# A decoder trunk on eight cores: one common schedule of items with dense products between the attention's units, and masks, rotations and transposes on other engines

**Profile.** One profiled execution on the slowest core, in us unless ns is written; L12 is line 12 of the kernel. 1 busy time (PEld: TensorE's weight loads), 2 busy tenths in 40 slices (PEclk: granted clock), 3 DMA queues, 4 the chain that ended last, 5 costly groups with the idle time before them and its releaser, 6 DMA issues.

```text
span 4782.2 us, 71043 instructions; the slowest of 8 cores (4773.0 to 4782.2 us)
## 1 busy us (share of the span) xinstructions
PE 4351.1 (91%) x24288; PEld 2103.2 (44%) x24288; DVE 2150.4 (45%) x3450; ACT 1671.1 (35%) x2673; POOL 321.5 (7%) x612
## 2 busy tenths in 40 slices
PE   6988989999998898999979889899999988989998
PEld 2544444444354443444425444444444544434443
DVE  6644425334554434544546344254345544244444
ACT  3256343111336534211242663431122364342112
POOL 0000010000000010000100001000000000100000
PEclk9977999999998899999979779999999878999999
DMA  4200333223220042222452003322233101422224
GB/s 107 45 5 1 49 49 45 39 39 49 38 43 1 12 65 42 39 40 40 85 127 45 3 1 59 49 39 40 38 48 49 27 1 19 68 39 34 40 38 110
DMA packets 108482, 204.45 MB, mean 43 GB/s; under 512 B 12144, under 2 KB 12272, under 8 KB 107632
## 3 DMA queue, kind: packets, MB, share of 16 engines
q0 software_dynamic: 87552, 159.42, 22.6%
q1 hardware_dynamic: 20592, 40.49, 2.9%
HBM read 342.47 MB, written 16.78 MB: 75 GB/s over the span
## 4 chain that ended last, share of the span: by engine, by line
PE 81%; DVE 7%; ACT 6%; issue 4%; SPq 1%; DMA 1%; DVEq 0%; ACTq 0%; POOLq 0%
PE pp L275 55%; PE pp L388 6%; PE pp L356 5%; PE pp L333 5%; PE pp L285 2%; PE pp L310 2%; ACT E L605 2%; PE pp L359 2%; ACT bA L512 1%; ACT E L643 1%; PE pp L446 1%; SPq L217 1%; PE pp L458 1%; DVE bX L696 1%; DVE Ost L837 1%
## 5 line engine op out<-in xcount | busy, mean ns | idle before, releaser
L275 PE MATMUL pp<-bX,wb 128*128 128x512 bf16 x8192 | 1815.7, 381 | 34.4 <-ACT U L555 14.2
L275 PEld LDWEIGHTS pp<-bX,wb 128*128 128x128 bf16 x8192 | 800.4, 98 | 1008.2 <-issue 65.3
L275 PE MATMUL pp<-bA,wb 128*128 128x512 bf16 x4096 | 892.2, 380 | 10.1 <-DVE hT L704 8.4
L704 DVE TENSOR_TENSOR hT<-pp,hT 128x512 f32<-128x512 f32 x768 | 523.8, 690 | 675.1 <-PE pp L275 674.2
L661 ACT ACTIVATE tF<-pp 128x512 f32<-128x512 f32 x512 | 305.7, 597 | 1221.0 <-PE pp L275 1220.2
L605 ACT ACTIVATE E<-pp 128x1024 bf16<-128x1024 f32 (+3 forms) x640 | 561.1, 894 | 348.4 <-PE pp L388 330.6
L275 PEld LDWEIGHTS pp<-bA,wb 128*128 128x128 bf16 x4096 | 401.0, 98 | 498.0 <-issue 18.9
L246 POOL DMA_DIRECT2D wb<-wst x608 | 321.3, 529 | 4426.5 <-PE pp L275 4021.0
L909 DVE TENSOR_TENSOR bA<-tF 128x512 bf16<-128x512 f32 x512 | 353.7, 692 | 526.2 <-ACT tF L661 526.2
L388 PE MATMUL pp<-bV,E 128*128 128x129 bf16 x4352 | 433.3, 251 | 53.7 <-DVE Ost L839 52.1
L356 PE MATMUL pp<-bA 64*128 64x512 bf16 (+3 forms) x1280 | 359.4, 416 | 109.4 <-ACT E L605 94.0
(11 more groups left out here) (103 smaller groups left out, 2421.5 us busy)
## 6 DMA issues: line engine op xcount, KB each, us to landing
wb<-wst POOLq DMA_DIRECT2D x608, 256.0 KB, 3.8
hT<-xT SPq DMA_DIRECT2D x64, 256.0 KB, 12.2
outT<-hT SPq DMA_DIRECT2D x64, 256.0 KB, 3.5
U<-memT SPq DMA_DIRECT2D x4, 1024.0 KB, 5.6
tI<-pos SPq DMA_DIRECT2D x8, 256.0 KB, 3.7
U<-lamg SPq DMA_DIRECT2D x1, 384.0 KB, 5.1
U<-consts SPq DMA_DIRECT2D x1, 192.0 KB, 7.4
cst<-consts SPq DMA_DIRECT2D x1, 48.0 KB, 1.8
```

Source lines behind the costliest of these rows:

```text
L275: mm = t_.matmul(ps[b][:, 0:width], lhsT=w[:, k, :], rhs=rhs(k, t), start=(k == 0), stop=(k == KC - 1))
L704: v.tensor_tensor(out=hcol(ci, t), in0=ps[b], in1=hcol(ci, t), op=ALU.add).then_inc(*added.at(name + (ci, t)))
```

**Timings so far.**

| | before |
|---|---|
| median of 3 | 4784.46 us (4781.58 to 5282.41) |
| the profiled execution's own time | 4783.19 us |
| its span | 4782.2 us, mean granted clock 0.935 |
| PE busy | 4351.1 us (91%) |
| DVE, ACT, POOL busy | 2150.4, 1671.1, 321.5 us |
| chain of waits | PE 81%, DVE 7%, ACT 6%, issue 4% |
| exponential of attention, L605 | 561.1 us in 640, mean 894 ns |
| transposes on TensorE, L366 | 30.9 us in 256 |

**Reference program.**

```python
for l in range(2):                                   # D_MODEL 1024, SEQ 2048, 256 memory tokens
    proj = rms_norm(h, g) @ w_in[l]                  # 1024 -> 3072: q, k, v (4 heads x 2 x 64; v 4 x 128), 3 conv parts
    q, k = rotary(q), rotary(k)                      # first 16 of each 64 channels
    # differential attention, causal: two softmaxes per head, w = p0 - lam * p1
    o = rms_norm(w @ v, subln_g, eps=1e-5) * (1 - lambda_init)
    u = c_gate * hc                                  # short gated convolution, 3 taps over time
    conv = b_gate * (cw[0]*u[t-2] + cw[1]*u[t-1] + cw[2]*u[t])
    h = h + concat(o, conv) @ w_mix_out[l]
    xn = rms_norm(h, g2); kv = rms_norm(mem, gm) @ w_xkv[l]          # cross-attention, 4 heads x 256
    h = h + (softmax(((xn @ w_xq[l]) @ k.T) / 16) @ v) @ w_xo[l]
    h = h + square(relu(rms_norm(h, g3) @ w_ff1[l])) @ w_ff2[l]      # 1024 -> 4096 -> 1024
return rms_norm(h, final_g)
```

**Patch.** A function `schedule` makes one list of items, which all five engines walk through in the same order. What differs from before:

- Attention is cut into 144 units, taken in pairs (72 slots); two short diagonal parts share a unit. In each slot one dense product of 8 matmuls (q and k of the coming head, convolution parts, output product of the first two tiles) stands between the values of the two units. Exponentials have 4 buffers instead of 2.
- The causal mask is put on by GpSimd (`affine_select`) after the exponential; the rotation is a `stream_shuffle` and bf16 products on VectorE; the finished block is transposed by a DMA.
- Cross-attention has the products `wqk` (keys with the transposed query weights, in place of q of all positions) and `vwo` (values with the output weights, in place of the output product).
- Each norm's squares, sum and scaling are done by tile among other products; the next sequence's first tile is loaded and normed ahead.
- Six weight buffers; the last feed-forward chunks lie in `bC`.

```diff
+    for hh in range(4):
+        for qc in range(NT):
+            q = TC * qc
+            block = [(hh, qc, [(j, 0, q, TC)], TC) for j in range(4 * qc + 1)]
+            block.append((hh, qc, [(4 * qc + 1, 0, q + 128, 384), (4 * qc + 3, 384, q + 384, 128)], TC))
+            block.append((hh, qc, [(4 * qc + 2, 0, q + 256, 256)], 256))
...
+            for slot in range(n_slot):
+                u = 2 * slot
...
+                    p.add("scores", s, l, u + 2)
+                    p.add("scores", s, l, u + 3)
...
+                    p.add("values", s, l, u)
+                    if LAST[u]:
+                        block_end(slot, u)
+                        background(slot, 0.5)
+                    filler(slot)
+                    p.add("values", s, l, u + 1)
...
-                            if diag:
-                                mm = t_.matmul(ps[b][:, 0:128], lhsT=identb[:], rhs=maskneg[:], start=False, stop=True)
...
+                            m = p.affine_select(out=e[:, :, off:off + 128], in_=e[:, :, off:off + 128], pattern=[[0, 2], [1, 128]],
+                                                compare_op=ALU.is_ge, fill=0.0, base=0, channel_multiplier=-1)
...
-                        t_.matmul(ps[b], lhsT=permb[:], rhs=E[n % 2][:, 0:TC], start=True, stop=True) \
...
+                    step(v.stream_shuffle(out=Eq.bitcast(F32)[:, 2, :], in_=Eq.bitcast(F32)[:, n % 2, :], mask=TURN))
...
-                            mm = t_.transpose(ps7b[:, a * 128:(a + 1) * 128], obw[:, a * 128:(a + 1) * 128], identb[:])
...
+                    q.dma_start_transpose(out=bA[:, b[2], cols(b[3])].rearrange("p (a q) -> p a q", q=128),
+                                          in_=obw[:, block_no(b) % 2, :]).then_inc(*turned[block_no(b) % 2].at(b))
...
+                elif kind == "wqk":
...
+                            mm = t_.matmul(out[:, d * MEM:(d + 1) * MEM], lhsT=wt[:, 2 * i + d, :], rhs=keysT(2 * hh + dc), start=(dc == 0), stop=(dc == 1))
...
+                elif kind == "vwo":
...
+                        mm = t_.matmul(out, lhsT=valsT(2 * hh + dc)[:, mt * 128:(mt + 1) * 128], rhs=wt[:, 4 * hf:4 * hf + 4, :],
+                                       start=(dc == 0), stop=(dc == 1))
...
+                elif kind == "x_scores":
...
+                        for k in range(KC):
+                            c0 = k * 1024 + hh * MEM + mt * 128
+                            mm = t_.matmul(outs[mt], lhsT=wqkF[:, c0:c0 + 128], rhs=bX[:, k, cols(t)], start=(k == 0), stop=(k == KC - 1))
...
+                elif kind == "x_out":
...
+                    for hh in range(4):
...
+                        for mt in range(2):
+                            c0 = (2 * hh + mt) * 1024 + c * 128
+                            mm = t_.matmul(out, lhsT=bCf[:, c0:c0 + 128], rhs=Xw(t, hh)[:, mt * TC:(mt + 1) * TC],
+                                           start=(hh == 0 and mt == 0), stop=(hh == 3 and mt == 1))
```

More of the change, by code:

```diff
@@ new lines, with __init__, add, ring @@
+FIRST = [u == 0 or UNITS[u][:2] != UNITS[u - 1][:2] for u in range(len(UNITS))]
+LAST = [u + 1 == len(UNITS) or UNITS[u][:2] != UNITS[u + 1][:2] for u in range(len(UNITS))]
+class Plan:
+    def __init__(self):
+        self.items, self.bank, self.chunks, self.live, self.freed_at = [], 0, [], {}, {}
+        self.rows, self.relus = 0, 0
+    def add(self, *item):
+        self.items.append(item)
+    def ring(self, lo=0, hi=8):
+        b = max(lo, self.bank) if self.bank < hi else lo
+        self.bank = b + 1
+        return b
+    def weight(self, c, last):
+        if c not in self.live:
+            self.live[c] = len(self.chunks)
+            self.chunks.append(c)
+            assert len(self.live) <= NSLOT
+            assert len(self.chunks) <= NSLOT or len(self.chunks) - 1 - NSLOT in self.freed_at
+        g = self.live[c]
+        if last:
+            self.freed_at[g] = len(self.items)
+            del self.live[c]
+        return g, last
@@ new lines, in schedule, with squares, total, normal @@
+def schedule():
+    p = Plan()
+    spread = {}
+    def squares(name):
+        p.add("squares", name)
+    def total(name, lo=0, hi=8):
+        p.rows += 1
+        spread[name] = p.rows % 2
+        p.add("total", name, p.ring(lo, hi), p.rows % 2)
+    def normal(name, ks):
+        for k in ks:
+            p.add("normal", name, k, spread[name])
+    def gemm(kind, key, c, last, lo=0, hi=8, bank=None):
+        g = p.weight(c, last)
+        p.add(kind, key, p.ring(lo, hi) if bank is None else bank, g)
@@ L72, in chunk_order @@
     for s in range(NSEQ):
         for l in range(DEPTH):
[L74 to L104, removed]
@@ L107 @@
[L107 to L117, removed]
+            base = l * NCH
+            nm = lambda what, t: (s, l, what, t)
+            if s == 0 and l == 0:
+                p.add("setup")
+                p.add("angles", 0, 0)
+                squares(nm("mix", 0))
+                p.add("angles", 0, 1)
+            first = s == 0 and l == 0
+            p.add("ones", s, l)
@@ new lines, in schedule @@
+            n_rot = 0
+            owed = []
+            for t in range(NT):
+                if first:
+                    total(nm("mix", t))
+                    normal(nm("mix", t), range(KC))
+                    if t + 1 < NT:
+                        squares(nm("mix", t + 1))
+                    if t < 2:
+                        p.add("angles", 0, t + 2)
+                elif t == 1:
+                    if l == 0:
+                        total((s - 1, DEPTH - 1, "fin", 3))
+                        normal((s - 1, DEPTH - 1, "fin", 3), range(KC))
+                        squares(nm("mix", 1))
+                        total(nm("mix", 1))
+                        normal(nm("mix", 1), range(KC))
+                    else:
+                        total(nm("mix", 3))
+                elif t > 1 and l == 0:
+                    squares(nm("mix", t))
+                    total(nm("mix", t))
+                    normal(nm("mix", t), range(KC))
+                for hh in range(4):
+                    gemm("v", (s, l, hh, t), base + W_V + hh, t == NT - 1)
+                    if l and t == 0 and hh < 2:
+                        normal(nm("mix", 2), range(4 + 2 * hh, 6 + 2 * hh))
+                    if l and t in (1, 2) and hh in (1, 3):
+                        k = 4 * (t - 1) + hh - 1
+                        normal(nm("mix", 3), range(k, k + 2))
+                for which in range(2):
+                    gemm("qk", (s, l, 0, which, t, n_rot), base + W_QK + which, t == NT - 1)
+                    if owed:
+                        p.add("rope", *owed.pop(0))
+                    owed.append((s, l, 0, which, t, n_rot))
+                    n_rot += 1
@@ new lines, in conv @@
+            def conv(cc, t, part):
+                return "conv_" + part, (s, l, cc, t), base + W_CONV + 3 * cc + "huc".index(part), t == NT - 1
+            for t in range(NT):
+                for part in "huc":
+                    if part == "c":
+                        p.add("taps", (s, l, 0, t))
+                    gemm(*conv(0, t, part))
+                    if owed:
+                        p.add("rope", *owed.pop(0))
+            fill = []
+            convs = [conv(cc, t, part) for cc in range(1, 4) for t in range(NT) for part in "huc"]
@@ new lines, in schedule @@
+            for hh in range(1, 4):
+                fill += [("qk", (s, l, hh, which, t, n_rot + 8 * (hh - 1) + 4 * which + t), base + W_QK + 2 * hh + which, t == NT - 1)
+                         for which in range(2) for t in range(NT)]
+                fill += convs[:10]
+                convs = convs[10:]
+            fill += convs
+            n_conv = len(fill)
+            mix = [("mix", (s, l, ci + d, t), base + W_MIX + ci + d, t == 1) for ci in range(0, 8, 2) for t in range(2) for d in range(2)]
@@ new lines, in schedule, with background @@
+            fill += mix
+            turns, blocks = deque(), deque()
+            p.add("scores", s, l, 0)
+            p.add("scores", s, l, 1)
+            n_slot = len(UNITS) // 2
+            def background(slot, budget):
+                while budget > 0:
+                    if blocks and blocks[0][0] <= slot:
+                        _, cost, item = blocks.popleft()
+                    elif turns and turns[0][0] <= slot:
+                        _, cost, item = turns.popleft()
+                    else:
+                        break
+                    p.add(*item)
+                    budget -= cost
@@ new lines, in filler @@
+            def filler(slot):
+                kind, key, c, last = fill[slot]
+                while len(turns) > (1 if kind == "qk" else 0 if kind == "conv_c" else 2):
+                    p.add(*turns.popleft()[2])
+                gemm(kind, key, c, last, bank=7)
+                if kind == "qk":
+                    turns.append((slot + 1, 1.6, ("rope",) + key))
+                if kind == "conv_u":
```

(205 more changed lines are left out.)

1344 lines of the change are left out of this document (643 added, 701 removed).

**Predicted.** The prediction took TensorE as the bound (busy 4351 of 4782 us). From 4784 us it took 208 for work removed, 55 for cross-attention, 300 idle and 115 clock, added 30 of cost: 4136, predicted as 4140, range 4020 to 4290.

**Outcome.** New time over old: 0.9059, so faster.

| | before | after |
|---|---|---|
| times compared, us | 4781.58 and 4784.46 | 4319.43 and 4346.74 |
| ratio of these times, 95% interval | | 0.9059 [0.8936, 0.9183] |
| span of the profiled execution | 4782.2 | 4318.4 |
| PE busy | 4351.1 | 3899.8 |
| PE idle (span less busy) | 431.1 | 418.6 |

In many executions of both kernels one die ran at a lower clock; all times compared here are from executions without that. The kernel is about 9.4% faster. Between the two profiled executions 464 us went: 451 of them are busy time of TensorE, and only 12 are idle time. So what single groups lost can't be added up to the 451.)

A forecast was written before the change was run, and what follows sets the result against it.

The forecast's parts named there:

- Masks, rotations and transposes off TensorE, 208 us: On TensorE, masks cost 128.2 us, rotations 48.5 and transposes 30.9; all 208 us were to leave that engine.
- Their new places, 30 us of cost: New waits of a diagonal unit for GpSimd's mask, or the output product for the last DMA transpose: some 30 us.
- The strongest way to the other side: In attention, GpSimd's slow mask holds TensorE 5 us at each of 128 diagonal units: 640 us, ending near 4780 us.
- Cross-attention by weight products, 55 us: In cross-attention, about 672 matmuls per sequence and layer instead of 736, at 0.215 us each: 55 us saved.
- Clock and pace of scores and values, 115 us: In attention, dense products between units raise the clock from 0.76 to about 0.95; scores and values shrink some 115 us.
- 300 us of idle time filled: Interleaved dense products cover waits for norm squares, exponentials and block evacuation: 300 of TensorE's 431 idle us filled.

**Why the prediction was wrong.**

It said 4140 us, in a range of 4020 to 4290; the kernel takes 4319 to 4347, and 4319 in the profiled execution. The direction was right, the size was not: 648 us were taken off in the sum, 464 came between the profiled executions. The main cause of the speedup is busy time taken off TensorE, which bounds this kernel: 451 of the 464 us. Idle time gave 12. The sum had 378 us for busy time (work removed and a better clock), 300 for idle time and 30 of new cost, so it was 288 us too high on idle time, 73 too low on busy time, and 30 too high on cost.

The largest part of the gain lies in attention. With the changed kernel's dense products moved out of it, attention takes 185 us against 245 before in the pass that was compared, of four. Leaving the mask products out of the kernel before, and nothing else, made the attention of that pass 28 us shorter; the rest of the 60 us was not taken apart.

- **Masks, rotations and transposes off TensorE, 208 us: the products are gone; the masks' price came out, by another way.** Without its masks the kernel before went from 4782 to about 4661 us, close to their 128 us. But 61 us came back as waits for exponentials, and this was made up by something that the prediction did not have: each mask stood between two score products of 64 rows and kept them from running side by side. Without masks the scores' busy time fell from 359 to 255 us. That the sum of the two is near 128 is luck. The rotations (48.5) and transposes (30.9) were not tried alone.
- **Their new places, 30 us of cost: nothing to be seen.** GpSimd's mask takes 0.45 us, and no wait of TensorE in the changed kernel names GpSimd; DMA transposes hold no product up. The strongest way to the other side (5 us for each diagonal unit) did not come about. The waits of TensorE for weights, which the same engine fetches, rose from 2 to 20 us, all in the products for the memory's keys and values.
- **Cross-attention by weight products, 55 us: plausible, not isolated.** Output product and cross-attention fell by 29 us in the pass that was compared, 116 us in four if the others are alike; that holds the fewer products, the 51 us of waits for the softmax sums that went (61.0 to 10.0), and new waits of 20 us for weights and 17 us for a copy of ScalarE against it.
- **Clock and pace of scores and values, 115 us: too small; they lost 270 us of busy time** (359.4 + 433.3 to 174.1 + 348.7). The clock in attention rose from 0.80 to 0.95 as forecast. But the reason given, the dense products between the units, was hardly needed for it: with them moved out the clock there was 0.92, and the kernel before had 0.86 once its masks were left out, against 0.79 with them. And the prediction priced those rows by the clock alone. A pair of score products on the two halves of the array takes 0.39 us in the trace of before and two pairs together 0.60 us in that of after, so putting two units together saves time at the same clock.
- **300 us of idle time filled: this is the step that failed.** Idle time fell from 431 to 419 us. The waits named did go for the most part (for the attention's exponentials 94 to 7 us, for block ends 52 to some 5, for the cross-attention's exponentials 61 to 10, for norm squares 113 to 57), 240 us of them, but about as much came in their place. The dense products between the units are all written to one PSUM bank, and each waits until VectorE or ScalarE has emptied it behind their other work: 99 and 60 us. Further 66 us are waits for the first normed tiles, at the start and at the change of sequence. The prediction compared the engines' loads in a slot (4 us of TensorE, 3 of ScalarE) and did not ask when the bank of a product comes free.

Three runs of the changed kernel show this. With the dense products moved out of attention it took 4374 to 4380 us (4430 in one of five), and TensorE's idle time on one core was 435 us against 420 with them in it: they filled next to none. With the taps of the convolution merely placed earlier in the order it took 4259 to 4273, and the longer of the two waits fell from 99 to 33 us. With a second bank (had by leaving the column of softmax sums out) it took 4191 to 4212, and both waits went.

The rule stands in the Trainium skill too, in Perfetto Trace Analysis, section Matmuls: independent groups of matmuls should rotate through different PSUM banks, so that the evacuation of one overlaps the products of the next. By this, the trace agrees: 159 us of waits with one bank, none of them with two.

The bank is not the whole of the missing 288 us, though. With the second bank that core still idled 331 us, against 432 in the kernel before: some 90 us are the bank's, as half of its 159 us turned into waits for exponentials and block ends. Another 44 us are the start, where the first squares stand behind the tables of angles (TensorE idles 85 of the first 120 us, against 42 before).

What stays open is how the remaining gain divides among rotations, transposes, paired scores, the buffers for the exponentials, cross-attention and the norms by tile; these were read from the traces and not undone one by one. The start (one wait of 52.0 us for the first squares) and the waits for freshly normed tiles (66 us) were not tried either, so how much of the missing idle time they would give back is not shown.

**What to carry to other kernels.**

When work of a busy engine is interleaved into a stage that waits, follow the buffer of the inserted work, and not just the engines' loads: from its last matmul, through what stands in front of its consumer in that engine's order, to the next product that wants the bank. If that way is longer than a slot, a second bank, or an earlier place for the consumer's inputs, is worth more than more products to fill in (here over 100 and about 50 to 90 us, against 28 to 61 for the whole interleaving). And price small products by what they take in the arrangement to come (pairs, neighbours, clock) before adding a term for the clock alone: here the masks took 168 us of busy time with them and not the 128 of their own row, as they had split pairs of products. When a kernel's order is made anew, look at what stands ahead of the first product too.

**What the runs showed of the hardware.**

- A wait of TensorE cost more than its length. After 3.11 us of standstill the granted clock was 0.50 (1.2 GHz), and the next eight matmuls took 3.25 us instead of 1.89. In the attention slots a dense matmul took 250 ns on average (120.3 us for 480), against 215 in feed-forward. The Trainium skill, TensorE: Matmul & The Clock Gate, section What's actually happening, says that the default state is throttled and that activity releases it; the trace agrees.
- Two score products with 64 rows each, on the two halves of the array, ended together: 0.39 us for both, where each alone lasts 0.37 to 0.39 us in the records. With a mask product of 128 rows between them they ran one after the other, and the step took 1.02 us; in none of the 256 diagonal steps did the two start together. The Trainium skill, TensorEngine Tiling (Array Packing), section Theoretical Speedup, gives up to 2x for a small dimension of 64 or less; the trace shows four such products of 512 columns in 0.60 us, where eight products of 128 rows took 1.89.
- In the attention of one pass the clock was 0.79 with TensorE busy 196 of 235 us, and 0.86 with it busy 155 of 207 us once the mask products were left out.
- The mask by GpSimd is cheap and out of the way: 256 `affine_select` of 256 elements a partition, 0.45 us each, and no engine waited for one in the changed kernel (TensorE waited 2.4 and 2.5 us in all in two of the kernels made from it). A DMA transpose of a 128x512 block took 2.4 us to land.
